# A ninth double unit of expert weights in flight, splits side by side, and seams in another order

**Trace summary.** One profiled execution on the slowest core, in us unless ns is written; L12 is line 12 of the kernel. 1 busy time (PEld: TensorE's weight loads), 2 busy tenths in 40 slices (PEclk: granted clock), 3 DMA queues, 4 the chain that ended last, 5 costly groups with the idle time before them and its releaser, 6 DMA issues.

```text
span 1069.9 us, 14489 instructions
## 1 busy us (share of the span) xinstructions
PE 1040.5 (97%) x6092; PEld 725.1 (68%) x6092; DVE 521.8 (49%) x735; ACT 399.0 (37%) x532; POOL 7.9 (1%) x24
## 2 busy tenths in 40 slices
PE   8999999999999999999899999999999999999996
PEld 7988889999883434343398888999998634343432
DVE  6859857856751111111187697586566411111112
ACT  6675446555431111111175744465543211111112
POOL 0000000000000000000000000000000000000000
PEclk9999999999999999999999999999999999999999
DMA  9535543335789999999855355433468899999993
GB/s 347 186 135 182 178 167 143 140 137 205 295 315 398 428 428 427 428 427 428 366 198 197 118 199 194 143 117 138 156 252 291 344 428 429 428 427 427 428 428 165
DMA packets 28870, 301.40 MB, mean 282 GB/s; under 512 B 3200, under 2 KB 3840, under 8 KB 4992
## 3 DMA queue, kind: packets, MB, share of 16 engines
q1 hardware_dynamic: 28080, 296.73, 69.6%
q10 hardware_dynamic: 720, 3.67, 0.9%
HBM read 299.34 MB, written 1.05 MB: 281 GB/s over the span
## 4 chain that ended last, share of the span: by engine, by line
PE 86%; DMA 8%; DVE 3%; issue 1%; ACT 1%; SPq 0%; DVEq 0%; POOL 0%; POOLq 0%
PE pS L1241 26%; PE pair L1121 8%; PE pair L1123 8%; PE pair L1122 7%; PE pair L1158 7%; PE pair L1159 7%; PE pair L1160 7%; DMA vat<-experts 3%; DMA wide<-experts 3%; PE pS L1329 2%; PE pO L1180 2%; PE pS L1342 1%; PE pair L1168 1%; PE pO L1416 1%; PE pair L1169 1%
## 5 line engine op out<-in xcount | busy, mean ns | idle before, releaser
L678 DVE TENSOR_TENSOR low<-raws,high 128x2048 fp32r<-128x2048 f32 x86 | 196.4, 2289 | 108.9 <-ACT high L364 108.9
L364 ACT ACTIVATE high<-raws 128x2048 fp32r<-128x2048 f32 x86 | 164.5, 1917 | 36.7 <-PE pair L1160 15.7
L1121 PE MATMUL pair<-high,act_h 128*128 128x512 f32 x352 | 141.0, 401 | 0.5 <-DVE act_l L961 0.5
L1158 PE MATMUL pair<-act_h,high 128*128 128x256 f32 x480 | 138.2, 288 | 0.0
L1123 PE MATMUL pair<-high,act_l 128*128 128x512 f32 x352 | 137.4, 390 | 0.0
L1122 PE MATMUL pair<-low,act_h 128*128 128x512 f32 x352 | 137.2, 390 | 0.0
L1241 PE MATMUL pS<-wide,s 128*64 128x512 f32 x576 | 129.0, 596 | 7.6 <-DMA wide<-experts 6.2
L1159 PE MATMUL pair<-act_l,high 128*128 128x256 f32 x480 | 135.7, 283 | 0.0
L1160 PE MATMUL pair<-act_h,low 128*128 128x256 f32 x480 | 135.7, 283 | 0.0
L1241 PE MATMUL pS<-raws,s 128*64 128x512 f32 x576 | 128.7, 596 | 0.4 <-DVE s L701 0.4
L1241 PEld LDWEIGHTS pS<-wide,s 128*64 128x64 f32 x576 | 39.6, 137 | 84.7 <-issue 70.8
(11 more groups left out here) (224 smaller groups left out, 1425.3 us busy)
## 6 DMA issues: line engine op xcount, KB each, us to landing
raws<-stream SPq DMA_DIRECT2D x88, 1024.0 KB, 4.9
raws<-experts SPq DMA_DIRECT2D x36, 2048.0 KB, 18.2
wide<-experts SPq DMA_DIRECT2D x36, 2048.0 KB, 19.9
vat<-experts SPq DMA_DIRECT2D x12, 2048.0 KB, 20.8
s<-experts SPq DMA_DIRECT2D x12, 2048.0 KB, 18.3
vat<-blockdiag ACTq DMA_DIRECT2D x2, 1024.0 KB, 6.5
vat<-norm_rows ACTq DMA_DIRECT2D x3, 512.0 KB, 3.6
xs<-x_in SPq DMA_DIRECT2D x2, 512.0 KB, 4.5
```

The lines of the kernel that those rows point to most:

```text
L364: nc.scalar.activation(high[:, s, :], raws[:, s, :], ACT.Copy).then_inc(high_ready, 1)
L678: nc.vector.tensor_tensor(low[:, s, :], raws[:, s, :], high[:, s, :].bitcast(f32), ALU.subtract).then_inc(low_ready, 1)
L1121: mm(outs[t], xh(k0 + k, t), high[:, slot, w], start=start and k == 0, stop=False)
L1158: mm(o, high[:, slot, w], xh[:, k, :], start=k == 0, stop=False)
```

**Timings so far.**

- median of 3 runs: 1069.83 us (1069.34 to 1070.69)
- profiled execution: time, span: 1071.72 us, 1069.9 us
- PE busy: 1040.5 us, 97%
- DVE, ACT busy: 521.8 us, 399.0 us
- DMA: 301.40 MB, mean 282 GB/s
- granted TensorE clock: 0.997
- chain that ended last: PE 86%, DMA 8%, DVE 3%

**Reference program.**

```python
def hybrid_layer(x, ...):
    h = rmsnorm(x, norm1)
    proj = h @ w_in                       # 1024 x 8704: q, k, v, u, g, merge gates
    attn = three dilated sliding windows of attention, mixed by their denominators
    rec = rg_lru(causal_conv(u)); lru_out = gelu(g) * rec
    mixed = gate_a * (attn @ w_proj_attn) + gate_l * (lru_out @ w_proj_lru)
    x = x + mixed @ w_out
    return x + moe_ffn(rmsnorm(x, norm2), ...)

def moe_ffn(h, ...):                      # top-1 of 4 groups, then top-2 of its 4 experts
    for e in range(16):
        act = silu(xt @ w_gate[e]) * (xt @ w_up[e])      # 1024 x 512 each
        out = out + combine[:, e:e + 1] * (act @ w_down[e])
```

**Modification.** The ring's order is rotated so that doubles 1 to 8 go to its eight buffers and double 0 to a ninth, the whole of `lru_h` and `lru_l` together, once a layer (the first pair's outputs are written there once double 0 has been used). It is issued between units 41 and 42 of the weight stream. `high` and `low` of a slot now lie side by side, so that each of the last three projection units frees one double buffer. The loop over ring rounds is unrolled. The scatter multiplies all `y_h` first and waits for `y_l` only then. The transposes at a layer's start go column by column over both tiles. VectorE's split of unit 1 comes ahead of two small operations. The warming matmuls read `att_l` instead of `y_h`.

```diff
+ONCE = RING
-        with (nc.sbuf_tensor("high", [P, SLOTS, UCOL], f32r) as high,
-              nc.sbuf_tensor("low", [P, SLOTS, UCOL], f32r) as low):
+        with nc.sbuf_tensor("split", [P, 2 * SLOTS, UCOL], f32r) as split:
             pass
+        high, low = (split[:, :, :].rearrange("p (s a) n -> p a s n", a=2)[:, a, :, :] for a in range(2))
-        ring = [raws 0:2, raws 2:4, s03, wide 0:2, wide 2:4, wide 4:6, raws 4:6, vat]
+        ring = [raws 2:4, s03, wide 0:2, wide 2:4, wide 4:6, raws 4:6, vat, raws 0:2, lru_full32]
+            def load_double(flow, d, row):
+                j = (d - 1) % RING if d else ONCE
+            def load_rest(flow, before, row, first):
+                for d in range(first, DOUBLES):
+                    if d:
+                        eng.wait_ge(flow.unit_used, before + 2 * (d + 1))
+                    load_double(flow, d, row)
                     if u == 39:
                         eng.wait_ge(qk_done, l * 8 + 8)
                         load_first(l, 6)
+                    if u == 41:
+                        eng.wait_ge(w_used, l * W_UNITS + (38 + SLOTS))
+                        load_first(l, 0)
                 eng.wait_ge(pv_done, l * 4 + 4)
                 load_first(l, 7)
-                for u, j in ((W_UNITS - 3, 1), (W_UNITS - 1, 0)):
+                for u, j in ((W_UNITS - 3, 1), (W_UNITS - 1, 8)):
                     eng.wait_ge(low_ready, l * W_UNITS + (u + 1 + SLOTS))
                     load_first(l, j)
-                for u, doubles in ((W_UNITS - 2, (4,)), (W_UNITS - 1, (3, 5))):
+                for u in range(W_UNITS - SLOTS, W_UNITS):
                     eng.wait_ge(w_used, l * W_UNITS + (u + 1 + SLOTS))
-                    for j in doubles:
-                        load_first(l, j)
+                    load_first(l, 3 + u % SLOTS)
                 eng.wait_ge(h2_low, l * 4 + 4)
                 load_first(l, 2)
-                with eng.Fori(1, M_UNITS // AHEAD) as i:
-                    load_round(main, l * M_UNITS + i * AHEAD, l * DOUBLES + i * RING)
+                load_rest(main, l * M_UNITS, l * DOUBLES, RING + 1)
...
             def scatter(flow, n, i, half):
-                eng.wait_ge([flow.y_low0, flow.y_low1][half], n * PAIRS + (i + 1))
-                for t in range(NT):
-                    mm(pair[t][:, cols], pt_01[i % 2][:, t * P:(t + 1) * P], y_h[:, cols], start=i == 0, stop=False)
-                    ins = mm(pair[t][:, cols], pt_01[i % 2][:, t * P:(t + 1) * P], y_l[:, cols], start=False,
-                             stop=i == PAIRS - 1)
+                for part, y in enumerate((y_h, y_l)):
+                    eng.wait_ge([[flow.y_high0, flow.y_high1], [flow.y_low0, flow.y_low1]][part][half],
+                                n * PAIRS + (i + 1))
+                    for t in range(NT):
+                        ins = mm(pair[t][:, cols], pt_01[i % 2][:, t * P:(t + 1) * P], y[:, cols],
+                                 start=i == 0 and part == 0, stop=i == PAIRS - 1 and part == 1)
...
-                for t in (1, 0):
-                    eng.wait_ge([xn0_ready, xn1_ready][t], l + 1)
-                    for c in range(8):
+                eng.wait_ge(xn1_ready, l + 1)
+                eng.wait_ge(xn0_ready, l + 1)
+                for c in range(8):
+                    for t in (1, 0):
```

More of the change, by code:

```diff
@@ L46 @@
 DOUBLES = NE * 3
+SLOT_USES = [len(range(1 + j, DOUBLES, RING)) for j in range(RING)] + [1]
 M_UNITS = NE * 6
@@ L121, in build @@
         act_l = sb("act_l", [P, 2048], f32r)
-        lru_h = sb("lru_h", [P, 2048], f32r)
-        lru_l = sb("lru_l", [P, 2048], f32r)
+        with nc.sbuf_tensor("lru", [P, 4096], f32r) as lru:
+            pass
+        lru_full32 = sb("lru_full32", [P, 4096])
+        lru_h, lru_l = lru[:, 0:2048], lru[:, 2048:4096]
         att_h = sb("att_h", [P, 1024], f32r)
@@ L161, in build @@
         xn = s0[:, 0:2048].rearrange("p (t d) -> p t d", t=NT)
-        ring = [raws[:, 0:2, :].rearrange("p s n -> p (s n)"), raws[:, 2:4, :].rearrange("p s n -> p (s n)"),
-                s03[:, 24:24 + 2 * UCOL]]
+        ring = [raws[:, 2:4, :].rearrange("p s n -> p (s n)"), s03[:, 24:24 + 2 * UCOL]]
         ring += [wide[:, 2 * j:2 * j + 2, :].rearrange("p s n -> p (s n)") for j in range(3)]
-        ring += [raws[:, 4:6, :].rearrange("p s n -> p (s n)"), vat[:, D:D + 2 * UCOL]]
+        ring += [raws[:, 4:6, :].rearrange("p s n -> p (s n)"), vat[:, D:D + 2 * UCOL],
+                 raws[:, 0:2, :].rearrange("p s n -> p (s n)"), lru_full32[:, :]]
         g_half = s2[:, 0:1024].rearrange("p (t d) -> p t d", t=NT)
@@ L204, in __init__ @@
             def __init__(self, tag):
-                self.unit_in = [sem(f"{tag}_unit_in{m}") for m in range(RING)]
+                self.unit_in = [sem(f"{tag}_unit_in{m}") for m in range(RING + 1)]
                 self.unit_used = sem(f"{tag}_unit_used")
@@ L289, in load_tables, with load_first @@
                               ).then_inc(table_in, 16)
-            def load_double(flow, j, row):
-                eng.dma_start(ring[j], experts[ds(row + j, 1), :, :].rearrange("o p n -> (o p) n")
+            def load_double(flow, d, row):
+                j = (d - 1) % RING if d else ONCE
+                eng.dma_start(ring[j], experts[ds(row + d, 1), :, :].rearrange("o p n -> (o p) n")
                               ).then_inc(flow.unit_in[j], 16)
[L295 to L303, removed]
+            def load_first(l, d):
+                load_double(main, d, l * DOUBLES)
+            def load_rest(flow, before, row, first):
[3 more added lines that the diff above has]
+                    load_double(flow, d, row)
             for l in range(LAYERS):
@@ L331, in _ @@
                 more = eng.value_load(flag[0:1, 0:1], min_val=0, max_val=1)
-                with eng.Fori(1, M_UNITS // AHEAD) as i:
-                    load_round(main, l * M_UNITS + i * AHEAD, l * DOUBLES + i * RING)
+                load_rest(main, l * M_UNITS, l * DOUBLES, RING + 1)
                 with eng.If(more > 0):
                     eng.wait_ge(main.unit_used, l * M_UNITS + (M_UNITS + AHEAD))
+                    eng.wait_ge(main.x_added, (l + 1) * 2 * NT)
                     settled(eng)
                     with eng.Fori(0, MORE) as q:
-                        with eng.Fori(0, M_UNITS // AHEAD) as i:
-                            load_round(over_flow, (rounds + q) * M_UNITS + i * AHEAD,
-                                       l * DOUBLES + i * RING)
+                        load_rest(over_flow, (rounds + q) * M_UNITS, l * DOUBLES, 0)
+                        eng.wait_ge(over_flow.x_added, (rounds + q) * (2 * NT) + 2 * NT)
+                        settled(eng)
                     eng.wait_ge(over_flow.unit_used, (rounds + MORE) * M_UNITS + AHEAD)
@@ L360, in split_w @@
                 if u < SLOTS:
-                    eng.wait_ge(main.unit_used, l * M_UNITS + (6 + u + 1))
+                    eng.wait_ge(main.unit_used, l * M_UNITS + (6 + 2 * u + 1))
                 else:
@@ L675, in split_w @@
                 if u < SLOTS:
-                    eng.wait_ge(main.unit_used, l * M_UNITS + (9 + u + 1))
+                    eng.wait_ge(main.unit_used, l * M_UNITS + (7 + 2 * u + 1))
                 eng.wait_ge(high_ready, l * W_UNITS + u + 1)
@@ L749, in _ @@
             nc.vector.memset(ones[:, :].bitcast(f32), 1.0)
-            nc.vector.memset(y_h[:, 0:512].bitcast(f32), 0.0).then_inc(table_zero, 1)
+            nc.vector.memset(att_l[:, 512:1024].bitcast(f32), 0.0).then_inc(table_zero, 1)
             nc.vector.memset(g8[:, :, :], -3.0e38).then_inc(table_zero, 1)
@@ L767, in _ @@
                                         ).then_inc(xn1_ready, 1)
-                eng.wait_ge(main.unit_used, l * M_UNITS + 10)
+                eng.wait_ge(main.unit_used, l * M_UNITS + 8)
                 for half in range(2):
@@ L784, in _ @@
                                                    ).then_inc(hT_low, 1)
+                split_w(l, 1)
                 rw = cur[:, C_RW:C_RW + 20 * KD].rearrange("p (k n) -> p k n", k=KD)
@@ L790, in _ @@
                 nc.vector.tensor_tensor(sp[:, 1, :], lam, sp[:, 0, :], ALU.max).then_inc(elam_ready, 1)
-                split_w(l, 1)
                 split_w(l, 2)
@@ L1163, in scatter @@
             def scatter(flow, n, i, half):
-                eng.wait_ge([flow.y_low0, flow.y_low1][half], n * PAIRS + (i + 1))
                 cols = slice(512 * half, 512 * half + 512)
-                for t in range(NT):
-                    mm(pair[t][:, cols], pt_01[i % 2][:, t * P:(t + 1) * P], y_h[:, cols], start=i == 0, stop=False)
-                    ins = mm(pair[t][:, cols], pt_01[i % 2][:, t * P:(t + 1) * P], y_l[:, cols], start=False,
-                             stop=i == PAIRS - 1)
-                    if i == PAIRS - 1:
-                        ins.then_inc(flow.moe_done, 1)
+                for part, y in enumerate((y_h, y_l)):
```

(9 more changed lines are left out.)

**Predicted.** The DMA queue was taken to bound the expert stage's end, where doubles fetched ahead run out. Savings of 6.8 us from the ninth double and 0.8 from the scatter: 1069.8 - 7.6, predicted 1062.0 us, range 1059.3 to 1066.3.

**Effect.** Run time stayed within half a per cent, down by 0.34%.

The changed kernel takes 1066.99 us (median of 17 runs, 1065.89 to 1068.53), beside 1070.69 us before in the same rounds: ratio 0.9966, 95% interval 0.9959 to 0.9972, so 3.7 us less (3.0 to 4.4). The forecast was 1062.0 us, with terms that add up to 7.6 us less, in a range of 1059.3 to 1066.3. The direction was right, the size about double what came, and the measured time lies 0.7 us above the range.

What follows compares the result with a forecast made beforehand.

Steps and rivals of the forecast that it cites:

- What bounds the stage: Expert stage: TensorE spends about 26 us on six doubles, the DMA queue 29.5; the eight fetched ahead run out just before its end.
- That a ninth double saves less than a load, since double 9's issue stays where it was: Expert stage: double 9, still issued at 329.2 us, lands 3.4 us earlier; stall falls from 4.4 to about 1; 6.8 in all.
- Up to 0.4 us a layer from the scatter: Last scatter: starting with the high part avoids a 0.44 us wait for the low part; up to 0.8 us in all.
- Some tenths either way from the transposes: Seam between the layers: the reordered transposes and splits give or cost some tenths of a us.
- The danger named, the extra load delaying units 42 and 43: Weight stream: extra 2 MB between units 41 and 42 delays their splits; 9.8 us lost against 7.6 gained, 1072 us; held unlikely.

**Why the prediction was right in direction and wrong in size.**

**The main cause.** The net gain is that of the ninth double alone. With its early load taken back, and the layout, the earlier release of buffers, the transposes and the scatter left as changed, the kernel took 1070.04 us, the time of the kernel before (1070.24 in the same rounds). With the ninth double ahead it took 1066.99, beside 1070.69 for the kernel before. So the ninth double is worth 3.0 to 3.5 us in both layers together, where two whole loads would be 9.8. One thing that cuts it down is that the DMA queue runs empty behind it: in the changed kernel the queue moved 4 GB/s between 326 and 330 us of the span, since the nine doubles had landed or were landing and double 9, the tenth, could not be issued before two doubles were used. Moving a different double (4, not 0) into the ninth buffer, so that double 9 waits for one double and not two, took another 2.0 to 2.5 us off (1064.51, beside 1070.24).

**What bounds the stage: right.** The prediction said that TensorE uses six doubles in 26 us where the queue needs 29.5, so that doubles fetched ahead run out at the stage's end. The queue did need 4.94 us a double (187.6 us for 38 loads, against a forecast of 4.92). TensorE's idle time in 500 to 527 us of the span, the end of the first stage, was 4.4 us before, 1.8 with nine doubles ahead, and 0.7 with nine and the smaller gap. With only eight ahead and all else changed it was 2.8, in a stage that started 1.0 us later than before; so part of the fall in this fixed window is a shift and not the ninth double's.

**That a ninth double saves less than a load, since double 9's issue stays where it was: right in kind, mis-sized.** This is the step that failed: the saving of 3.4 us a layer was too large. It put double 9's landing at 340.0 us before and 336.6 after, 3.4 us a layer; in the first layer it landed at 339.5 and 337.4, 2.1 us apart, and the last double of the stage came 1.96 us earlier. Three small errors, all to one side, make up the 1.3 us:

- The landing of a load with nothing ahead of it was built from the median of one-megabyte loads, 4.9 + 2.46 = 7.4 us. The 2 MB load into the empty queue took 7.9 us, 0.5 more.
- Double 9's issue was read as 325.40 + 3.78 = 329.2 us. The 3.78 of a merged row reaches to the end of its second issue, which itself takes 0.33, so the issue was at 328.85. After the change it stood at 329.50, 0.3 later than reckoned: the first stage starts 0.8 us later, because two waits in front hold the launch's transposes back.
- Double 9's old landing was reckoned back from the last double with an even 4.92 us each, 340.0, where the DMA view has 339.5.

For a load with nothing ahead of it, DMA: Bandwidth & Descriptors of the Trainium skill, section Anatomy of one DMA, has a fit of about 2.0 us fixed plus the bytes at 436 GB/s, measured on loads issued from GpSimd. An estimate by it is 6.8 us, and by that the miss would be larger. The load here went out from SyncE, and its measured 7.9 us counts.

The whole miss is more than this landing. In the two profiled executions the last addition of the second layer (by the start of the row that holds the last two) comes 4.94 us earlier, where 7.6 were forecast. The parts, forecast and then read from the traces:

| | forecast | traces |
|---|---|---|
| both stages, from double 2's issue to the last double | 6.8 us less | 5.4 less (2.78 and 2.66) |
| from the last double to the last addition, both layers | 0.8 less | 0.1 less |
| launch, up to double 2's issue in the first layer | not in the sum | 0.8 more |
| seam between the layers | some tenths either way | 0.2 less |

Even the 5.4 us are not all the ninth double's. With eight ahead and all else changed the two stages were already 1.65 and 0.49 us shorter than before. By the medians both layers together gained 3.7 us and not 4.9; the profiled execution of the kernel before lay 1.0 us above its median.

A shorter estimate comes closer. A ninth double brings one load, 4.9 us, and the first refill waits for one more double's use, about 3.6 us (16 matmul records of a double take 3.65). In a queue that empties in between, 4.9 - 3.6 = 1.3 us a layer is left, 2.6 in both, where 3.0 to 3.5 were measured. With eight ahead the last double came 1.3 us later in the first layer (526.30 against 525.00) but 2.2 us later, counted from the stage's start, in the second.

**Up to 0.4 us a layer from the scatter: wrong.** The wait of 0.44 us stood in the row of a weight load. TensorE's matmuls were still busy there with the warming matmuls issued just ahead, as the timeline of the kernel before shows:

```profile
531.82 1.67 PE L1229 MATMUL pS<-act_h,ones 128*128 128x512 f32 x6
533.49 0.50 PE L1168 MATMUL pair<-lru_h,att_l 128*128 128x512 f32 x1
```

They end at 533.49, where the scatter begins. Idle time of the loader under a busy multiplier was no time to be won here: the new order measured 0.02 to 0.07 us.

**Some tenths either way from the transposes: about right in sum, missed in one place.** At the seam between the layers the new order gained about 0.2 us (310.94 us against 311.16 from the last addition to double 2's issue with the old order). At the launch, which the prediction didn't look at, tile 1 is ready 2 us before tile 0, and waiting for both moved the first unit back by 1.0 us. With the order put back the kernel took 1066.76 us, no measurable difference.

**The danger named, the extra load delaying units 42 and 43: did not come.** SyncE's timeline has the first load of expert weights and double 2, before and then after, with the extra load between them:

```profile
255.49 0.33 SPq L292 DMA_DIRECT2D raws<-experts  x1
...
318.19 0.33 SPq L292 DMA_DIRECT2D s<-experts  x1
```

```profile
256.30 0.33 SPq L297 DMA_DIRECT2D raws<-experts  x1
...
319.01 0.33 SPq L297 DMA_DIRECT2D s<-experts  x1
```

The distance is 62.70 us before and 62.71 after. The version without the ninth double ahead still had this load in that place, at the time of the kernel before.

**What to carry to other kernels.**

A buffer more in a ring helps a bandwidth-bound stage only as long as the queue stays busy: count the time from the last load ahead to the first refill. If the queue empties in between, the extra buffer is worth only part of a load, here 1.5 to 1.8 us of 4.9 in each layer. Give the extra buffer to a block that is used later, so that the first refills keep their early releases, and check the second refill as well as the first, since a gap closed in one place can open in the next: here the move took another 2.0 to 2.5 us off, though the first refill of the first layer went out 3.5 us earlier. Read the idle time of TensorE from the matmul rows, and a merged issue row from its start to the end of its last issue.

**What the runs showed that was not expected.**

A 2 MB load into an empty queue lands 7.7 to 7.9 us after its issue, about 3 us more than the 4.9 us that the same bytes cost behind another load. So in these traces a queue that has run empty pays about 3 us before bytes are usable again. A short gap costs part of that: with double 4 in the ninth buffer the queue fell to 16 GB/s for one microsecond (333 to 334 us), and doubles 9 and 10 landed 6.5 us apart (334.5 and 341.0) instead of 4.9. The same 38 loads of the first layer took 187.6 us in the changed kernel, 188.4 with only the order of some transposes put back, and 186.6 with only eight doubles ahead, so a gain of a few tenths can't be read off one pair of traces.
